# RMS norms summed by column tiles with a chain per span, and the experts' context products in two batches

## The diff under test

`Norm` loses VectorE's additions. TensorE takes each squared pair as it comes: eight matmuls by 32 columns of ones, in four column tiles, that add up in one bank, so that a span's sums lie as 128 x (w/4). Mean, root and inverse are taken per span, and four matmuls by a broadcast column of the identity spread a span. Ahead of the first spreading stand the squares and sums of six pairs (`AHEAD`); later pairs' squares stand between ScalarE's scalings, their sums and the next span's spreading between the consumer's products (`between`). The scaling's ring has two buffers in place of four. In the norm with the experts' sums ahead of it (layer 2), sums stand between the transposes. In the experts with context, the small fp32 products move out of the units into batches: after every fourth up unit and every second down unit. The large products signal `used` at once, raw pieces come free by `few_up` and `few_down`.

```diff
+    AHEAD = PAIRS + 2
...
+    def activate(self, act, ready=None):
+        first = self.NP if ready is not None else min(self.AHEAD, self.NP)
+        for r in range(first):
+            self.square(act, r, ready)
+        self.root(act, 0)
+        for q in range(self.NP):
+            m, p = q // self.PAIRS, q % self.PAIRS
+            if first <= q + self.AHEAD < self.NP:
+                self.square(act, q + self.AHEAD)
+            if p == self.PAIRS - 1 and q + 1 < self.NP:
+                self.root(act, m + 1)
+            if not self.plain:
+                self.modulate(act, m, p)
...
+    def sum_pair(self, pe, r):
+        m, p = r // self.PAIRS, r % self.PAIRS
+        w = self.spans[m][2] // 4
+        pe.wait_ge(self.squared, r + 1)
+        for j in range(2):
+            for c in range(4):
+                mm = self.nc.tensor.matmul(self.ss[m][32 * c:32 * c + 32], self.ones[:, 0:32],
+                                           self.sq[r % 2][:, j, c * w:(c + 1) * w], start=(p + j == 0),
+                                           stop=(p == self.PAIRS - 1 and j == 1), tile_position=(0, 32 * c))
+        mm.then_inc(self.summed, 1)
...
+    def spread_one(self, pe, m):
+        w = self.spans[m][2] // 4
+        pe.wait_ge(self.inv_done, m + 1)
+        for c in range(4):
+            mm = self.nc.tensor.matmul(self.bc[:, m, c * w:(c + 1) * w],
+                                       self.ident[:, 32 * c:32 * c + 1].to_broadcast([P, P]), self.rs[m],
+                                       start=True, stop=True)
+        mm.then_inc(self.spread, 1)
+
+    def between(self, pe, m, k, sums=True):
+        r = m * self.PAIRS + k // 2 + self.AHEAD
+        if sums and k % 2 and r < self.NP:
+            self.sum_pair(pe, r)
+        if k == 5 and m + 1 < len(self.spans):
+            self.spread_one(pe, m + 1)
...
-    def add(self, dve, m, p):
...
-        self.nc.vector.tensor_tensor(total, total, self.work[r % 2][:, :, 0:w], ALU.add).then_inc(self.added, 1)
...
+        for q in range(self.NP):
...
+            if last and q + 1 < self.NP:
+                self.mean(dve, m + 1)
+            if self.split and p:
+                rest(q - 1)
+            if last and q + 1 < self.NP:
+                self.inverse(dve, m + 1)
+            if self.split and last:
+                rest(q)
...
+    FEW_UP, FEW_DOWN = KT // 2, FT // 2
...
-                    if e:
-                        sp.wait_ge(used if NG == 2 else lo_done, place[e - 1, 2 * c + 1] + 1)
+                    if e and NG == 1:
+                        sp.wait_ge(lo_done, place[e - 1, 2 * c + 1] + 1)
+                    elif e and c < UP // 2:
+                        sp.wait_ge(few_up, UP // FEW_UP * (e - 1) + 2 * c // FEW_UP + 1)
+                    elif e:
+                        sp.wait_ge(few_down, FT // FEW_DOWN * (e - 1) + (2 * c - UP) // FEW_DOWN + 1)
...
-                        for j in range(4 if NG == 2 else 0):
+                        mm.then_inc(used, 1)
+                        if NG == 2 and k % FEW_UP == FEW_UP - 1:
+                            few_hidden(e, range(k + 1 - FEW_UP, k + 1))
+
+                def few_hidden(e, ks):
+
+                    for k in ks:
+                        for j in range(4):
                             mm = nc.tensor.matmul(
                                 pC[32 * j:32 * j + 32, 0:2 * P].rearrange("p (a f) -> p a f", a=2), x_few[:, k],
                                 piece(e, k).rearrange("p (a f) -> p a f", a=2)[:, :, j * P:(j + 1) * P],
                                 start=(k == 0), stop=(k == UP - 1), tile_position=(0, 32 * j))
-                        mm.then_inc(used, 1)
+                    mm.then_inc(few_up, 1)
```

More of the change, by code:

```diff
@@ L169, in first_low, with multiply @@
                                      ).then_inc(self.split_done[b], 1)
-    def multiply(self, pe, b, ordinal, rhs, kt, spans, ps, rows=P, ready=None):
+    def multiply(self, pe, b, ordinal, rhs, kt, spans, ps, rows=P, ready=None, norm=None):
         pe.wait_ge(self.split_done[b], ordinal + 1)
@@ L181, in multiply @@
                                                start=(k + j == 0), stop=(k == kt - 1 and j == 2))
-        mm.then_inc(self.ps_full[b], 1)
+                    if norm is not None and (c, k, j) == (len(spans) - 1, kt - 1, 2):
+                        mm.then_inc(self.ps_full[b], 1)
+                if norm is not None:
+                    norm.between(pe, c, k)
+        if norm is None:
+            mm.then_inc(self.ps_full[b], 1)
     def multiply_parted(self, pe, b, ordinal, rhs, kt, spans, ps, ready, value):
@@ L433, with __init__ @@
     PAIRS = KT // 2
-    def __init__(self, nc, s, ones, ident, groups, g_vec, ss, bc, work=None):
-        self.nc, self.ones, self.ident, self.groups, self.g_vec, self.ss, self.bc = (nc, ones, ident, groups, g_vec,
-                                                                                     ss, bc)
+    AHEAD = PAIRS + 2
+    def __init__(self, nc, s, ones, ident, groups, g_vec, bc, work=None, rs=None):
+        self.nc, self.ones, self.ident, self.groups, self.g_vec, self.bc = nc, ones, ident, groups, g_vec, bc
         self.spans = [(n, c0, min(512, gr[2] - c0)) for n, gr in enumerate(groups) for c0 in range(0, gr[2], 512)]
-        self.first_tile = [sum(w for _, _, w in self.spans[:m]) // P for m in range(len(self.spans))]
-        self.TT = sum(w for _, _, w in self.spans) // P
+        self.NP = len(self.spans) * self.PAIRS
         self.split, self.plain = isinstance(groups[0][3], tuple), groups[0][4] is None
@@ L445, in __init__ @@
             work = [room[:, b] for b in range(4)]
[L446 to L450, removed]
+        if rs is None:
+            rs = s.sb("norm_rs", [P, P * len(self.spans)])
+        self.sq, self.work = work[0:2], work[2:4]
+        self.ss = [bc[:, m, 0:w // 4] for m, (_, _, w) in enumerate(self.spans)]
+        self.rs = [rs[:, P * m:P * m + w // 4] for m, (_, _, w) in enumerate(self.spans)]
+        self.g_loaded, self.squared, self.summed, self.mean_done = (s.sem("norm_g"), s.sem("norm_squared"),
+                                                                    s.sem("norm_summed"), s.sem("norm_mean"))
+        self.rooted, self.inv_done, self.spread, self.gain_done = (s.sem("norm_rooted"), s.sem("norm_inv"),
+                                                                   s.sem("norm_spread"), s.sem("norm_gain"))
         self.scaled, self.out_done, self.hi_done, self.lo_done = (s.sem("norm_scaled"), s.sem("norm_out"),
@@ L463, in load @@
                 sp.dma_start(self.g[:], self.g_vec.rearrange("(k p) -> p k", p=P)).then_inc(self.g_loaded, 16)
[L465 to L487, removed]
-        act.wait_ge(self.gain_done, len(self.groups))
[L489 to L503, removed]
@@ L505, in sums, with square @@
-    def sums(self, pe, m):
[L506 to L523, removed]
+    def square(self, act, r, ready=None):
+        m, p = r // self.PAIRS, r % self.PAIRS
+        if ready is not None:
+            act.wait_ge(ready, 2 * r + 2)
+        if r >= 2:
+            act.wait_ge(self.summed, r - 1)
+        self.nc.scalar.activation(self.sq[r % 2][:, :, 0:self.spans[m][2]], self.source(m, p), ACT.Square
+                                  ).then_inc(self.squared, 1)
@@ new lines, in root @@
+    def root(self, act, m):
+        act.wait_ge(self.mean_done, m + 1)
+        self.nc.scalar.activation(self.rs[m], self.rs[m], ACT.Sqrt).then_inc(self.rooted, 1)
+    def activate(self, act, ready=None):
[11 more added lines that the diff above has]
+                self.modulate(act, m, p)
@@ new lines, in modulate @@
+    def modulate(self, act, m, p):
+        n, c0, w = self.spans[m]
+        _, t0, _, dst, shift, _ = self.groups[n]
+        t, q = slice(t0 + c0, t0 + c0 + w), m * self.PAIRS + p
+        act.wait_ge(self.gain_done, len(self.groups))
+        act.wait_ge(self.scaled, q + 1)
+        for j in range(2):
+            k, x = 2 * p + j, self.work[q % 2][:, j, 0:w]
+            if self.split:
+                self.nc.scalar.activation(dst[0][:, k, t], x, ACT.Identity, bias=shift[:, k:k + 1]
+                                          ).then_inc(self.hi_done, 1)
+            else:
+                self.nc.scalar.activation(dst[:, k, t], x, ACT.Identity, scale=self.gain[:, n, k:k + 1],
+                                          bias=shift[:, k:k + 1]).then_inc(self.out_done, 1)
@@ new lines, in sums, with first_sums @@
+    def sums(self, pe, m):
+        for p in range(self.PAIRS):
+            self.sum_pair(pe, m * self.PAIRS + p)
+    def first_sums(self, pe):
+        for r in range(min(self.AHEAD, self.NP)):
+            self.sum_pair(pe, r)
[7 more added lines that the diff above has]
+        mm.then_inc(self.spread, 1)
@@ L536, in gains, with mean, inverse @@
                                                     ).then_inc(self.gain_done, 1)
-    def add(self, dve, m, p):
[L539 to L544, removed]
```

(128 more changed lines are left out.)

## What the kernel has to compute

```python
def rmsnorm(x, g):
    xf = x.astype(jnp.float32)
    y = xf * lax.rsqrt(jnp.mean(xf * xf, axis=-1, keepdims=True) + NORM_EPS)
    return (y * g.astype(jnp.float32)).astype(x.dtype)

def modulate_2(x, shift, scale):
    return rms_norm(x) * (1 + scale) + shift

def expert_choice_moe(h, w_router, w_gate, w_up, w_down):
    b, n, d = h.shape
    cap = EC_FACTOR * n // N_EXPERTS          # 128 latents, 32 of the context
    aff = jax.nn.softmax(jnp.einsum('bnd,de->bne', h, w_router).astype(jnp.float32), axis=-1)
    g, idx = lax.top_k(jnp.swapaxes(aff, 1, 2), cap)
    xs = jax.vmap(lambda hb, ib: hb[ib])(h, idx)
    hid = jax.nn.silu(jnp.einsum('becd,edf->becf', xs, w_gate)) * jnp.einsum('becd,edf->becf', xs, w_up)
    y = jnp.einsum('becf,efd->becd', hid, w_down) * g[..., None].astype(h.dtype)
    ...
```

## Baseline

| | |
|---|---|
| Time, median of 3 runs | 4953.11 us (4946.47 to 4955.85) |
| The profiled execution | 4949.38 us, span 4947.5 us |
| PE busy over the span | 4450.3 us (90%) |
| DVE busy | 2129.5 us (43%) |
| ACT busy | 1365.6 us (28%) |
| DMA, mean over the span | 97 GB/s |
| Matmuls with ones in the norms, 200 of them | median 352 ns each |
| Context's up products, each | 396 ns, four tiles side by side |

### Its profile

One profiled execution on the slowest core, in us unless ns is written; L12 is line 12 of the kernel. 1 busy time (PEld: TensorE's weight loads), 2 busy tenths in 40 slices (PEclk: granted clock), 3 DMA queues, 4 the chain that ended last, 5 costly groups with the idle time before them and its releaser, 6 DMA issues. The chain is left out here.

```text
span 4947.5 us, 88138 instructions
## 1 busy us (share of the span) xinstructions
PE 4450.3 (90%) x38558; PEld 3460.5 (70%) x38558; DVE 2129.5 (43%) x3034; ACT 1365.6 (28%) x2025; POOL 1069.1 (22%) x756
## 2 busy tenths in 40 slices
PE   6999996999998989999979899987999688997897
PEld 3878885899994568888858567764555574775776
DVE  2026544444443233422431244436655413444886
ACT  2114202222221110000022223223555212322674
POOL 2310122444432123333321010011211111000211
PEclk9998997999998989999979889998999798998998
DMA  7310100000007211111131100047887210003998
GB/s 278 98 49 1 48 22 27 4 4 4 4 4 304 93 34 51 47 47 51 47 102 26 43 5 1 24 169 263 272 274 225 84 38 22 1 22 111 325 375 286
DMA packets 322590, 480.24 MB, mean 97 GB/s; under 512 B 43665, under 2 KB 201322, under 8 KB 313042
## 3 DMA queue, kind: packets, MB, share of 16 engines
q1 hardware_dynamic: 301778, 399.61, 23.5%
q0 software_dynamic: 17024, 63.11, 4.6%
q10 hardware_dynamic: 3456, 12.58, 0.7%
HBM read 420.71 MB, written 54.53 MB: 96 GB/s over the span
## 5 line engine op out<-in xcount | busy, mean ns | idle before, releaser
L3871 DVE TENSOR_TENSOR l_experts_lo<-l_raw_room,l_experts_hi 128x1024 fp32r<-128x1024 f32 x256 | 300.5, 1222 | 64.3 <-ACT l_experts_hi L3807 64.1
L3807 ACT ACTIVATE l_experts_hi<-l_raw_room 128x1024 fp32r<-128x1024 f32 x256 | 256.3, 1059 | 69.3 <-PEq L69 34.0
L180 PE MATMUL mlp_ps<-h_hi,mlp_w_hi 128*128 128x512 f32 x512 | 200.6, 392 | 6.1 <-DVE h_lo L565 6.1
L180 PE MATMUL mlp_ps<-h_lo,mlp_w_hi 128*128 128x512 f32 x512 | 200.0, 391 | 0.0
L180 PE MATMUL mlp_ps<-h_hi,mlp_w_lo 128*128 128x512 f32 x512 | 199.9, 390 | 0.0
L1767 POOL TENSOR_TENSOR rec_lv<-rec_ab,rec_masks 128x512 f32<-128x512 f32 x120 | 145.0, 1225 | 243.6 <-DVE rec_ab L1684 157.2
L1703 DVE TENSOR_TENSOR rec_x<-rec_x,rec_all_ps 128x1024 f32<-128x1024 f32 (+1 forms) x100 | 111.4, 1114 | 194.0 <-PE rec_all_ps L1485 194.0
L2351 ACT ACTIVATE mlp_hid_hi<-mlp_pos 128x1024 f32 x32 | 34.0, 1062 | 569.3 <-DVE mlp_pos L2365 569.3
L155 POOL CAST mlp_w_hi<-mlp_w 128x1024 fp32r<-128x1024 f32 x64 | 68.4, 1069 | 501.7 <-issue 228.2
L180 PE MATMUL mlp_ps<-mlp_hid_hi,mlp_w_hi 128*128 128x512 f32 x448 | 174.3, 389 | 0.0
L180 PE MATMUL mlp_ps<-mlp_hid_lo,mlp_w_hi 128*128 128x512 f32 x448 | 174.3, 389 | 0.0
(11 more groups left out here) (734 smaller groups left out, 11605.3 us busy)
## 6 DMA issues: line engine op xcount, KB each, us to landing
l_raw_room<-in_w_gate_dram SPq DMA_DIRECT2D x128, 512.0 KB, 5.8
l_raw_room<-in_w_up_dram SPq DMA_DIRECT2D x128, 512.0 KB, 7.4
l_experts_raw_down<-in_w_down_dram SPq DMA_DIRECT2D x64, 1024.0 KB, 5.1
rec_out_w_ada<-in_w_ada_dram SPq DMA_DIRECT2D x24, 1024.0 KB, 12.2
mlp_w<-in_w_mlp_up_dram SPq DMA_DIRECT2D x32, 512.0 KB, 3.9
mlp_w<-in_w_mlp_down_dram SPq DMA_DIRECT2D x32, 512.0 KB, 3.6
l_choose_w_ada<-in_w_ada_dram POOLq DMA_DIRECT2D x16, 1024.0 KB, 16.8
l_in_w<-in_w_in_dram SPq DMA_DIRECT2D x18, 512.0 KB, 4.1
```

Source lines behind the costliest of these rows:

```text
L180: mm = self.nc.tensor.matmul(ps[0:rows, c, 0:n], w[b][:, k, 0:rows], x[:, k, t0:t0 + n], start=(k + j == 0), stop=(k == kt - 1 and j == 2))
L3807: nc.scalar.activation(hi[:, q % RING], piece(e, u), ACT.Copy).then_inc(hi_done, 1)
L3871: nc.vector.tensor_tensor(lo[:, q % RING], piece(e, u), hi[:, q % RING].bitcast(F32), ALU.subtract).then_inc(lo_done, 1)
```

## On the chip

Faster: a run takes 1.3% less time than it did.

The changed kernel takes 4883.8 us (median of 4 runs, 4879.66 to 4890.65), the kernel before in the same comparison 4949.79 us (4946.41 to 4955.85). The ratio is 0.9869, 95% interval 0.9856 to 0.9881, so 66 us or 1.3% are gone. The forecast was 4885 us.

A forecast was written before the change was run, and what follows sets the result against it. It took TensorE to bound the first layer's experts and the chain before the first scaling to hold the norms: 43 + 32 = 75 us, shaded to 68, giving 4885 us, range 4855 to 4922.

The forecast's parts named there:

- an alternation at 0.34 us: First layer's experts: changing to small matmuls and back costs 0.34 us; 8 fewer per expert save 43 us over 16 experts.
- The streaming part: First layer's experts: of 0.77 us a unit pays for its small matmuls, some 0.43 us is streaming.
- The opposite case: Experts: raw weights freed in bursts cost each 5 us beyond savings; kernel ends at 5000 us; slower by over 0.2%: 0.03.
- 32 us for six norms: All norms: shorter chains before the first scaling save 32 us in all, after most norms return part.
- The MLP: MLP's norm: the chain before the first scaling falls from 19.9 to about 10 us, and 9 us of gain stay.
- The final norm: Final norm, standing beside weight loads: 3 us gained, part of the shorter chain's gain being returned.
- The mixers' norms: Mixers' norms: 6 and 5 us gained; sums and spreads between TensorE-bound products cost 3 to 5 us.
- The choice of tokens: Token choice norms: 3 us with context, competing with transfers, and 6 us without; squares slip between ScalarE's scalings.
- The term of 6 us for the layer without context: Token choice norm in the layer without context: 6 us gained, with squares slipping between ScalarE's scalings.
- a shade of 7 us over all stages: Whole kernel: the 75 us sum shaded to 68 for bubbles at span changes and at each batch's edge.
- the large term: First layer's experts: batches of four and two leave 4 of 12 changes per expert, saving 43 us over 16 experts.

## Looking back

### Why the prediction was right, and where its terms were off

**The main cause.** The gain comes mostly from the experts of the layer with context. There TensorE multiplies each unit of weights by large products that use the whole width of 128 columns, and by small ones for the context's 32 tokens that run in column tiles of 32. The change puts the small ones into batches, which leaves 4 alternations per expert in place of 12. The prediction took TensorE as the bound there, priced an alternation at 0.34 us by the gap in the timeline, and made 8 x 0.34 x 16 = 43 us of it. The stage went from 471.4 to 424.7 us, 46.7 us. Each expert went from 27.84 to 24.96 us, which is 2.88 / 8 = 0.36 us per alternation. With the batches put into the kernel before and no norm touched, an expert took 24.94 us and the kernel 47 us less by the ratio (50 by the medians), of the 66 us in all. With the batches cut back to one unit in the changed kernel an expert took 27.83 us again and 47 us were lost, although the early signal for the ring of split weights was kept. Both directions give the same price, so the number of alternations is the cause.

**What an alternation is.** It changes two things, the width of the column tile and the number format (the large products are fp32r, the small ones plain fp32). The trace of the changed kernel tells them apart, where a batch is followed by transposes (fp32, full width) and these by fp32r products (full width). PE is a matmul, PEld a weight load, 128*32 or 128*128 the rows and columns of the tile, and the bracket the idle time ahead of it; the number formats are read from the kernel:

```profile
3582.39 1.93 PE L3758 MATMUL l_experts_pC<-l_raw_room,l_experts_x_few 128*32 128x256 f32 x32
...
3584.25 0.86 PEld L3731 LDWEIGHTS l_experts_pX<-ident,l_experts_xs 128*128 128x128 f32 x8 [0.41 <-issue]
3584.26 1.09 PE L3731 MATMUL l_experts_pX<-ident,l_experts_xs 128*128 128x128 f32 x8
...
3585.08 0.30 PEld L3776 LDWEIGHTS l_experts_pY<-l_experts_hi,l_experts_h_hi 128*128 128x128 f32 x2
...
3589.74 0.57 PEld L3735 LDWEIGHTS l_experts_pX<-ident,l_experts_xs 32*128 32x128 f32 x8 [0.17 <-issue]
3590.35 0.30 PEld L3776 LDWEIGHTS l_experts_pY<-l_experts_hi,l_experts_h_hi 128*128 128x128 f32 x2
```

From 32 to 128 columns within fp32 the weight load pauses for 0.41 us; from fp32 to fp32r at 128 columns there is no pause. So it is the width of the tiles that costs; the other direction, from fp32r to fp32 at full width, doesn't occur in this stage. A change of the tile's rows is cheaper: the last two lines show a pause of 0.17 us from 128 to 32 rows and none marked on the way back. The Trainium skill, "TensorEngine Tiling (Array Packing)", section Key Properties, has a rule for this: "Changing tiling mode (not just tile) drains the TensorE". The trace agrees for the width of the columns, with pauses of 0.35 to 0.41 us ahead of the first weight load after each change and none between the column tiles of one batch; for the rows it shows only the 0.17 us.

**The streaming part.** The prediction left 0.43 us per unit for the small products themselves. A batch of four units took 1.93 us and one of two 1.07 us, so a further unit costs (1.93 - 1.07) / 2 = 0.43 us at full clock. That term held.

**The opposite case.** The prediction feared that raw weights, coming free only at a batch's end, would starve TensorE. With batches of four and two this did not happen: it was busy for 340.00 of 340 us. The worry was sound all the same. With one batch of eight and one of four, TensorE stood idle 1.2 us per expert and the kernel was about 20 us slower than the changed one, less than the prediction had priced, which was 5 us per expert beyond what was saved.

**The norms: the sum held better than its terms.** The prediction said that the chain ahead of a norm's first scaling would halve to about 10 us, and that most norms would give part of it back. It added 32 us for six norms. The stages show 24.0 us against the kernel before, and 22.1 us against the kernel with the batches and the old norms. The times give 17 us, both as the changed kernel against that one and as the kernel with the new norms and batches of one unit against the kernel before, each ratio being known to some 6 to 10 us. The terms, forecast and measured:

- The MLP: 9 and 6.6 us. The first scaling came 10.8 us earlier after the first square (9.04 in place of 19.88 us), and some 4 us went back behind it; where, was not looked into.
- The final norm: 3 and 9.0 us. The prediction let the weight loads beside it set the stage's end. They didn't: before, VectorE scaled both spans in one go of 10.62 us at the very end, and the read-out of the product beside it waited for VectorE. Now the first span is scaled 8 us before the second.
- The mixers' norms: 6 and 5 forecast, 1.6 and 6.2 measured. In the first of them the first large product came 14.3 us earlier after the stage's start (12.6 us in place of 26.9), but the loop of products that follows took 42.4 us in place of 31.8. The windows view around the first products, first of the changed kernel, then two rows of the kernel before (stretch, length, busy time and count of PE, PEld, DVE, ACT, POOL, then granted clock, transfers' share, GB/s):

```profile
2565.00:2570.00 5.00, 1.16 (x8) 0.97 (x8) 3.66 (x7) 1.83 (x4) 3.77 (x3) 0.87 0.41 111
2570.00:2575.00 5.00, 4.90 (x12) 3.80 (x12) 4.76 (x7) 1.87 (x3) 0.00 (x0) 0.50 0.39 104
2575.00:2583.00 8.00, 6.93 (x56) 4.76 (x55) 3.23 (x6) 3.92 (x7) 0.00 (x0) 0.97 0.00 0
```

```profile
2592.00:2597.00 5.00, 4.64 (x20) 4.34 (x20) 2.88 (x5) 1.38 (x3) 0.00 (x0) 0.50 0.00 2
2597.00:2602.00 5.00, 4.35 (x19) 3.56 (x20) 5.00 (x8) 2.55 (x4) 0.00 (x0) 0.99 0.00 0
```

  In the second row TensorE has only half of its clock, 1.2 GHz, after it had been busy for 1.16 of 5 us while it waited for the first scaled tiles; 12 products at 0.43 in place of 0.23 us cost 2.3 us. In the kernel before, the same products ran at 0.99, since the low clock (0.50 up to 2597 us) lay in the sums and spreads ahead of them. Within the loop TensorE also stood idle for 2.4 us more (5.8 in place of 3.4), and sums and spreads between the products, busy for 5.2 us together, with their own changes of tile width, make up most of the rest.
- The choice of tokens: 3 and 6 forecast, 1.4 and -0.8 measured. With the old norms and the batches alone the first of the two was shorter by 1.3 us already, so only about 0.1 us of its 1.4 is the norm's. **The term of 6 us for the layer without context is the step that failed.** The first scaling came 6.2 us earlier there (10.46 us after the first square in place of 16.63), and ScalarE's next stretch gave all of it back:

```profile
4452.65 2.91 ACT L515 ACTIVATE l_h<-l_choose_norm_work,mod,l_choose_norm_gain 128x512 f32<-128x512 f32 x4
...
4458.28 0.29 DVE L573 TENSOR_SCALAR l_choose_norm_rs<-l_choose_pT 128x128 f32<-128x128 f32 x1 [2.87 <-PE l_choose_pT L525]
4458.60 0.31 ACT L485 ACTIVATE l_choose_norm_rs<-l_choose_norm_rs 128x128 f32<-128x128 f32 x1 [3.04 <-DVE l_choose_norm_rs L573]
4458.82 1.50 ACT L515 ACTIVATE l_h<-l_choose_norm_work,mod,l_choose_norm_gain 128x512 f32<-128x512 f32 x2
4458.95 0.95 DVE L577 RECIPROCAL l_choose_norm_rs<-l_choose_norm_rs 128x128 f32<-128x128 f32 x1 [0.38 <-ACT l_choose_norm_rs L485]
...
4462.47 5.80 ACT L515 ACTIVATE l_h<-l_choose_norm_work,mod,l_choose_norm_gain 128x512 f32<-128x512 f32 x8 [2.14 <-DVE l_choose_norm_work L620]
```

  Before, the 16 scalings of ScalarE stood in one piece of 11.39 us. Now they take 17.99 us from first to last (4450.28 to 4468.27): ScalarE waits 3.04 us until the second span's sums are done, since its root stands in the program ahead of the last scalings of the first span, then 2.14 us for root, inverse and spreading, and a square of 1.04 us and the root of 0.31 us lie between. The prediction had counted squares between the scalings here, and left waits to a shade of 7 us over all stages.

So that the forecast fits to about 1 us is partly luck. A term 4 us too small (experts) and terms 8 us too large in total (norms) make 4 us, which the shade of 7 us off the sum of 75 took up: these stages gained 46.7 + 24.0 = 70.7 us. The experts of the layer without context added 3.3 us that no term had, the start and the end took 4.2 us back, and the profiled executions differ by 69.6 us where the medians differ by 66. The mechanism of the large term is shown by experiment. How the norms' gain divides is read from the traces only.

### What to carry to other kernels

Where small products in column tiles stand among full-width ones and TensorE bounds the stage, count the changes of tile width: each round trip cost 0.36 us here, and gathering the small products paid until larger batches, which hold the buffers longer, left TensorE waiting (1.2 us idle per expert with one batch of eight and one of four). Choose the batch by when its operands' buffers must be loaded again, and not by the transfers' mean share: the kernel that starved had the lower mean. A chain that is cut into spans starts its first consumer sooner, but whatever each span's chain waits for should not stand in an engine's program ahead of work that is ready: in the last choice of tokens that order left ScalarE idle for 3.04 us. Another order was not run.

### What the runs showed of the hardware

- At full clock eight loads of 32-column weights stand within 0.16 us, and the products of the four column tiles run side by side: 32 matmuls of 0.38 us each took 1.93 us together.
- VectorE's reciprocal of 128x128 elements took 0.95 us, where multiply and add on the same 128x128 took 0.29 us; on 128x8 elements they took 0.20 and 0.17 us. Mean, root and inverse on the spread-out sums (0.29 + 0.31 + 0.95 us) took longer than on 128x8 (0.17 + 0.21 + 0.20 us).
- A mean transfer share of 0.87 went with 15.95 us of idle TensorE in 340 us (one batch each), and one of 0.95 with none (batches of four and two).
